# Expert loads of w_down paired, the loop body cut from ten items to five, and the activations transposed by sixteen small products

**Profiler page.** The page is one execution under the profiler, slowest core; times in us unless marked ns, Lnnn a source line. Parts: engine busy times, 40 slices in busy tenths (PEclk is TensorE's granted clock), DMA queues, the critical chain, the costliest instruction groups (busy, mean ns, idle before and its releaser), DMA issues.

```text
span 1180.3 us, 13665 instructions
## 1 busy us (share of the span) xinstructions
PE 1115.9 (95%) x5737; PEld 557.7 (47%) x5737; DVE 333.4 (28%) x609; ACT 258.6 (22%) x405; POOL 24.0 (2%) x64
## 2 busy tenths in 40 slices
PE   9999999999999999999999999899999899999987
PEld 8999888774333333433333333333333333333322
DVE  6786555762111111221111111111111111111112
ACT  6673447631111111111111111111111111111002
POOL 2002001000000000000000000000000000000000
PEclk9999999999999999999999999999999999999999
DMA  8744345789999999999999999999999999999995
GB/s 261 286 153 140 136 143 185 319 325 414 426 428 429 427 427 435 429 431 429 429 429 429 431 431 429 428 426 433 431 428 430 428 434 429 428 429 430 434 421 201
DMA packets 43267, 442.94 MB, mean 375 GB/s; under 512 B 6205, under 2 KB 8585, under 8 KB 24522
## 3 DMA queue, kind: packets, MB, share of 16 engines
q1 hardware_dynamic: 42746, 440.77, 89.4%
q0 software_dynamic: 464, 1.31, 0.3%
HBM read 441.02 MB, written 1.05 MB: 375 GB/s over the span
## 4 chain that ended last, share of the span: by engine, by line
PE 61%; DMA 33%; ACT 2%; DVE 2%; issue 1%; SPq 0%; DVEq 0%; ACTq 0%
PE bank L1688 33%; DMA ring<-in_w_gate_up_dram 20%; DMA xyqk<-in_w_gate_up_dram 10%; PE bank L1348 5%; PE bank L1349 5%; PE bank L1350 5%; PE bank L1790 3%; DMA spare_vz<-in_w_gate_up_dram 3%; PE bank L1681 3%; ACT conv L821 1%; PE bank L1752 1%; PE bank L1693 1%; PE bank L1746 1%; PE bank L1632 1%; DVE ringr L1065 1%
## 5 line engine op out<-in xcount | busy, mean ns | idle before, releaser
L1688 PE MATMUL bank<-ring,conv 128*64 128x512 f32 x1248 | 279.3, 596 | 11.1 <-ACT conv L821 8.6
L1224 DVE TENSOR_SCALAR conv<-bank 128x512 f32<-128x512 f32 x32 | 22.1, 692 | 687.8 <-PE bank L1688 687.8
L1688 PEld LDWEIGHTS bank<-ring,conv 128*64 128x64 f32 x1248 | 86.8, 137 | 181.3 <-issue 167.0
L1688 PE MATMUL bank<-ring,au 128*64 128x512 f32 x608 | 134.5, 594 | 16.8 <-DMA ring<-in_w_gate_up_dram 16.8
L813 ACT ACTIVATE conv<-conv 128x512 f32<-128x512 f32 x32 | 20.2, 630 | 470.5 <-DVE conv L1224 470.5
L1688 PE MATMUL bank<-spare_vz,conv 128*64 128x512 f32 x416 | 95.2, 605 | 5.7 <-ACT conv L821 2.7
L1348 PE MATMUL bank<-ringr 128*128 128x256 f32 (+1 forms) x304 | 97.5, 321 | 0.0
L1688 PEld LDWEIGHTS bank<-ring,au 128*64 128x64 f32 x608 | 42.6, 137 | 105.6 <-issue 79.9
L1688 PE MATMUL bank<-xyqk,conv 128*64 128x512 f32 x384 | 86.2, 596 | 3.3 <-ACT conv L821 2.7
L825 ACT ACTIVATE conv<-bank 128x512 f32<-128x512 f32 x31 | 18.5, 597 | 219.3 <-PE bank L1688 219.3
L885 DVE TENSOR_TENSOR ringr<-ring,ringr 128x2048 fp32r<-128x2048 f32 x25 | 57.5, 2298 | 15.2 <-ACT ringr L635 15.2
(11 more groups left out here) (311 smaller groups left out, 1138.2 us busy)
## 6 DMA issues: line engine op xcount, KB each, us to landing
ring<-in_w_gate_up_dram SPq DMA_DIRECT2D x29, 4096.0 KB, 39.7
ring<-in_w_down_dram SPq DMA_DIRECT2D x36, 2048.0 KB, 38.2
ring<-in_w_gate_up_dram SPq DMA_DIRECT2D x20, 2048.0 KB, 13.8
xyqk<-in_w_gate_up_dram SPq DMA_DIRECT2D x10, 4096.0 KB, 39.4
spare_vz<-in_w_gate_up_dram SPq DMA_DIRECT2D x9, 4096.0 KB, 38.9
ring<-in_w_in_dram SPq DMA_DIRECT2D x12, 2048.0 KB, 8.8
xyqk<-in_w_down_dram SPq DMA_DIRECT2D x12, 2048.0 KB, 37.7
spare_vz<-in_w_down_dram SPq DMA_DIRECT2D x12, 2048.0 KB, 38.3
```

What stands on the lines that cost most here:

```text
L1224: V.tensor_scalar(gmin, hg[:, :], LIMIT, None, ALU.min).then_inc(s_g, 1)
L1688: ins = mm(bank[hf * SL:(hf + 1) * SL, :], lhsT[hf], rhs[hf], start=start, stop=stop)
```

**Timings so far.**

- median of three runs: 1184.64 us (1182.16 to 1184.72)
- the profiled execution: 1182.07 us, its span 1180.3 us
- TensorE busy: 1115.9 us (95%), granted clock 0.995
- VectorE, ScalarE busy: 333.4 us (28%), 258.6 us (22%)
- moved by the DMA engines: 442.94 MB
- GB/s in slices 9 to 38 of 40: 414 to 435, then 421 in slice 39 and 201 in slice 40
- the chain that ended last: PE 61%, DMA 33%, ACT 2%, DVE 2%

**Computes.**

```python
def _moe(xn, w_router, b_router, w_gu, b_gu, w_dn, b_dn):      # 256 tokens, D_MODEL 1024, 32 experts, top 4
    logits = (xf @ w_router + b_router).astype(jnp.float32)
    top_val, top_idx = lax.top_k(logits, TOP_K)
    gates = jax.nn.softmax(top_val, axis=-1)
    ...
    def expert_block(args):                                    # once for each expert with its tokens
        tok, gate, e = args
        xb = xf[tok]
        hh = xb @ w_gu[e] + b_gu[e]                            # 1024 x 2048 float32
        g_h = jnp.minimum(hh[:, :D_FF], SWIGLU_LIMIT)
        u_h = jnp.clip(hh[:, D_FF:], -SWIGLU_LIMIT, SWIGLU_LIMIT)
        act = (u_h + 1.0) * (g_h * jax.nn.sigmoid(SWIGLU_ALPHA * g_h))
        out = act @ w_dn[e] + b_dn[e]                          # 1024 x 1024 float32
        return out * gate.astype(out.dtype)[:, None]

def reference(...):
    ...                                                        # input projection, SSD, mLSTM, w_out
    x = x + _moe(_rms_norm(x, norm_ffn_w[layer]), w_router[layer], ...)
    return _rms_norm(x, norm_final_w)
```

**Change tried.** The loop has five items and runs four times; a pass has three pairs of gathered tokens, of which the third holds one item, and the item that closes it does both gathers. Both chunks of w_down are one 4 MB load for items 8 to 29, and each partition holds eight consecutive rows of w_down, not four of each half. For the last two items the four chunks of w_gate_up are single 2 MB loads. The activations are transposed by sixteen products of 64x64 with the identity, and the bias product of an item stands ahead of them. The order of calls on VectorE follows the loop. Left out below are the code for further items and renamed parts of the load functions.

```diff
@@ -69,8 +69,10 @@
 NBUF = len(ORDER)
 FIRST, SECOND = 0, 1
 HEAD = 8
-CYCLE = 10
-LOOPS = 2
+CYCLE = 5
+LOOPS = 4
+LOOP_PAIRS = (CYCLE + 1) // 2
+PAIRS = HEAD // 2 + LOOP_PAIRS * LOOPS + (NE - HEAD - CYCLE * LOOPS) // 2
 SLOTW = 4096
 CW = SLOTW // KT
 UW = CW // 2
...
@@ -233,7 +235,7 @@
         Pg = x[:, 1, 768:1024].rearrange("p (t s) -> p t s", t=TT)
         PTg = x[:, 0, 768:1024].rearrange("p (t s) -> p t s", t=TT)
         PTg_last, actT_last, outS_last = Pm, XT[0], XT[1]
-        actw = act.rearrange("p (q r) -> p r q", q=4)
+        actw = act.rearrange("p (r c) -> p c r", r=8)
         posm, gall, mall = (tabs[:, n * TT * NV:(n + 1) * TT * NV].rearrange("p (t v) -> p t v", t=TT) for n in range(3))
         lg = sb("lg", [P, TT, NE])
         top = sb("top", [P, TT, 8])
...
@@ -328,10 +330,16 @@
 
         def pair_of(m):
 
-            return m // 2 if isinstance(m, int) else CYCLE // 2 * m[0] + (m[1] + HEAD) // 2
+            if isinstance(m, int):
+                return m // 2 if m < HEAD else PAIRS - (NE - m + 1) // 2
+            return LOOP_PAIRS * m[0] + HEAD // 2 + m[1] // 2
 
         def side(m):
-            return m % 2 if isinstance(m, int) else (m[1] + HEAD) % 2
+            return m % 2 if isinstance(m, int) else m[1] % 2
+
+        def closes_pair(m):
+
+            return side(m) == 1 or not isinstance(m, int) and m[1] == CYCLE - 1
 
         def number(m):
 
...
@@ -349,7 +357,7 @@
 
         def in_pair(k):
 
-            return CPE * HEAD <= k < CPE * (NE - 2) + 8 and (k % CPE < 4 or k >= CPE * (NE - 2))
+            return CPE * HEAD <= k < CPE * (NE - 2)
 
         def signal(m, c):
 
...
@@ -361,7 +369,7 @@
             k, b = ordinal(m, c), signal(m, c)
             count = sum(slot_of(g) == b for g in range(N_MIX)) + sum(n % NBUF == b for n in range(k + 1)
                                                                      if b % 2 == 0 or not in_pair(n))
-            return 16 * count if isinstance(m, int) else (2 if b % 2 else 6) * 16 * m[0] + 16 * count
+            return 16 * count if isinstance(m, int) else (0 if b % 2 else 3) * 16 * m[0] + 16 * count
 
         def over_fills(i, c):
 
...
@@ -403,7 +411,7 @@
         w_in_v = w_in[0].rearrange("(j p) n -> p j n", p=P)
         w_out_v = w_out[0].rearrange("(j p) n -> p j n", p=P)
         wgu_v = w_gate_up[0].rearrange("e (c p i) n -> e c p (i n)", c=2, i=4)
-        wdn_v = w_down[0].rearrange("e (h p q) n -> e h p (q n)", h=2, q=4)
+        wdn_v = w_down[0].rearrange("e (p r) n -> e p (r n)", r=8)
 
         block = ctx.enter_context(nc.Block())
 
...
@@ -489,7 +497,7 @@
 
                 buffer_released(m, c)
                 b, count = expert_buffer(m, c), len(pieces) + 1
-                src = wdn_v[m, c - 4, :, :]
+                src = wdn_v[m, :, (c - 4) * SLOTW:(c - 3) * SLOTW]
                 for q in range(count):
                     cols = slice(q * SLOTW // count, (q + 1) * SLOTW // count)
                     done = pieces[q] if q < count - 1 else full[b]
...
@@ -513,7 +521,8 @@
                 if c % 2 == 0:
                     buffer_released(m, c + 1)
                     q = ordinal(m, c) // 2 % (NBUF // 2)
-                    src = wgu_v[bass.ds(number(m), 1), c // 2, :, :].rearrange("e p n -> (e p) n")
+                    e = bass.ds(number(m), 1)
+                    src = (wgu_v[e, c // 2, :, :] if c < 4 else wdn_v[e, :, :]).rearrange("e p n -> (e p) n")
                     sp.dma_start(pairs[q], src).then_inc(full[signal(m, c)], 16)
 
             for m, c in ((1, 3), (1, 2), (0, 0), (0, 1), (1, 0), (0, 2), (0, 4), (0, 3), (0, 5), (1, 1), (1, 4), (1, 5)):
...
@@ -1226,8 +1235,8 @@
                 ve.wait_ge(s_sig, m + 1)
                 V.tensor_tensor(gsg, gmin, sig, ALU.mult).then_inc(s_gs, 1)
                 ve.wait_ge(s_gs, m + 1)
-                V.scalar_tensor_tensor(actw, ucl.rearrange("p (r q) -> p r q", q=4), 1.0,
-                                       gsg.rearrange("p (r q) -> p r q", q=4), ALU.add, ALU.mult).then_inc(s_act, 1)
+                V.scalar_tensor_tensor(actw, ucl.rearrange("p (c r) -> p c r", r=8), 1.0,
+                                       gsg.rearrange("p (c r) -> p c r", r=8), ALU.add, ALU.mult).then_inc(s_act, 1)
 
             add_h(0, 0)
             add_h(0, 1)
...
@@ -1266,19 +1275,29 @@
                 pick_bias(n + 1)
                 pick_gated(n + 1)
 
-            def main_pair(a, more):
-                swiglu(a * 2)
-                next_gated(a * 2)
-                swiglu(a * 2 + 1)
-                for g in range(2):
-                    ve.wait_ge(s_xg, a * 2 + 3 + g)
-                    gathered(g)
-                if more:
-                    pick((a * 2 + 4, a * 2 + 5))
-                next_gated(a * 2 + 1)
-            with ve.Fori(0, NE // 2 - 2) as a:
-                main_pair(a, True)
-            main_pair(NE // 2 - 2, False)
+            def item(n, following=None, picked=None):
+
+                swiglu(n)
+                if following is not None:
+                    for g in range(2):
+                        ve.wait_ge(s_xg, following * 2 + 1 + g)
+                        gathered(g)
+                if picked is not None:
+                    pick(picked)
+                next_gated(n)
+
+            with ve.Fori(0, HEAD // 2) as a:
+                item(a * 2)
+                item(a * 2 + 1, a + 1, (a * 2 + 4, a * 2 + 5))
+            with ve.Fori(0, LOOPS) as i:
+                n, p = i * CYCLE + HEAD, i * LOOP_PAIRS + HEAD // 2
+                item(n)
+                item(n + 1, p + 1, (n + 4, n + 4))
+                item(n + 2)
+                item(n + 3, p + 2, (n + 5, n + 6))
+                item(n + 4, p + 3, (n + 7, n + 8))
+            item(NE - 4)
+            item(NE - 3, PAIRS - 1)
             swiglu(NE - 2)
             next_gated(NE - 2)
             swiglu(NE - 1)
...
@@ -1746,20 +1765,24 @@
                     ins = E.transpose(bank[:, t * P:(t + 1) * P], Pg[:, t, :], ident[:, :])
                 ins.then_inc(s_pt, 1)
 
-            def transpose_act(n, bank):
-                pe.wait_ge(s_act, n + 1)
-                for q in range(4):
-                    ins = E.transpose(bank[:, q * P:(q + 1) * P], act[:, q * P:(q + 1) * P], ident[:, :])
-                ins.then_inc(s_atp, 1)
-
             def down_bias(n, bank):
                 pe.wait_ge(s_ptg, n + 1)
                 add_bias(bank, 2, True).then_inc(s_dnb, 1)
 
+            def transpose_act(n, bank, with_bias=False):
+                pe.wait_ge(s_act, n + 1)
+                if with_bias:
+                    down_bias(n, outb)
+                for f in range(8):
+                    cols = slice(f * SL, (f + 1) * SL)
+                    for hf in range(2):
+                        rows = slice(hf * SL, (hf + 1) * SL)
+                        ins = mm(bank[rows, cols], act[rows, cols], ident[rows, rows], start=True, stop=True)
+                ins.then_inc(s_atp, 1)
+
             def down_rows(n, f, weights, bank, lhs):
-                w, q, half = weights(4 + f // 4), f % 4, f // 4
-                lhsT = lhs[:, q * P + half * SL:q * P + (half + 1) * SL]
-                o = q * D
+                w, o = weights(4 + f // 4), f % 4 * D
+                lhsT = lhs[:, f * SL:(f + 1) * SL]
                 ins = column_tiles(bank, [lhsT] * 2, [w[:, o:o + 512], w[:, o + 512:o + 1024]], False, f == 7)
                 if f % 4 == 3:
                     ins.then_inc(used if f < 7 else s_dn, 1)
...
@@ -1807,11 +1830,12 @@
                             residual(1, c)
                     scatter(n - 1)
                 transpose_gates(n, outb)
-                if side(m) == 1:
+                if side(m) == 0:
+                    gather(pair_of(m) + 1, 0)
+                if closes_pair(m):
                     pe.wait_ge(s_ucl, n + 1)
-                gather(pair_of(m) + 1, side(m))
-                transpose_act(n, hg)
-                down_bias(n, outb)
+                    gather(pair_of(m) + 1, 1)
+                transpose_act(n, hg, with_bias=True)
                 down(n, weights, arrived)
 
             def last_items():
```

More of the change, by code:

```diff
@@ L501, in load_into @@
                 else:
-                    src = wdn_v[bass.ds(e, 1), c - 4, :, :].rearrange("e p n -> (e p) n")
+                    src = wdn_v[bass.ds(e, 1), :, (c - 4) * SLOTW:(c - 3) * SLOTW].rearrange("e p n -> (e p) n")
                 sp.dma_start(buffers[b], src).then_inc(full[b], 16)
@@ L1292, in _ @@
                     ve.wait_ge(s_sca, i + NE)
-                    ve.wait_ge(s_P, i + NE // 2)
+                    ve.wait_ge(s_P, i + PAIRS)
                     ve.wait_ge(s_Pg, i + NE)
@@ L1298, in _ @@
                     for g in range(2):
-                        ve.wait_ge(s_xg, i * 2 + NE + 1 + g)
+                        ve.wait_ge(s_xg, i * 2 + 2 * PAIRS + 1 + g)
                         gathered(g)
@@ L1857, in _ @@
                     for g in range(2):
```

(7 more changed lines are left out.)

**Effect.** The edit hardly moved the run time (-0.4%).

The changed kernel takes 1178.64 us (median of five runs, 1178.47 to 1179.94) against 1183.48 us for the kernel before, measured beside it (five runs, 1182.16 to 1184.72). The ratio is 0.996, with a 95% interval of 0.9947 to 0.9974, so it is 3 to 6 us faster. The forecast was 1185 us, with a range from 1179 to 1197 us.

The account below looks back on a forecast made before the run. The weights' stream and TensorE, with 33.6 us spare, were taken as nearly equal bounds. Added TensorE work of about 35 us against 33.6 us was a tie, so about no change, 1185 us, range 1179 to 1197 us.

Parts of the forecast that it names:

- two more boundaries: TensorE's loop: each further boundary costs the 2.49 us stall plus 1.7 us of slow first products; two more add 8 us.
- the change gives the stream the same bytes: Weights' stream: same bytes at about the same rate, so no more than 1 or 2 us from w_down's longer runs.
- The sixteen small products: TensorE, per item: sixteen 64x64 products replacing four transposes of 0.60 us cost 0.25 us more, 8 us over 30 items.
- The bias product with its place ahead: TensorE, per item: ahead of the transposes, no longer hidden by ScalarE's copy, it adds 0.36 to 0.47 us, 11 us over 30 items.
- the gathers: TensorE, fifth item of each loop pass: both gathers there mean four extra of 1.95 us, 8 us.
- The slower case: Small products at 0.6 us more per item make TensorE the bound, its excess giving 1196 us; chance of slower overall 0.41.
- The single last loads: Last gate/up pair: TensorE starts its first half early, gaining 3 to 4 us only if the stream still bounds; otherwise mostly lost.

**Why the prediction was wrong.**

The main cause of the measured gain: the time is set by the weights' stream to its end, and the change makes the stream faster and leaves less to do behind it, while the 28 us that it adds to TensorE in all fit into the 33.6 us in which TensorE had waited for loads. Undone one at a time in the changed kernel (1178.64 us), three parts cost: last gate/up loads in pairs again 3.5 us (1182.12 us), a loop of ten items again 3.4 us (1182.00 us), or 4.1 us with only TensorE's loop of ten (1182.73 us), and w_down in 2 MB loads 1.8 us (1180.41 us), each to within some 2 us. The sum, 8.7 us, is more than the 4.8 us gained. The added work of TensorE was not undone by itself, and the parts are not additive: the single last loads alone in the kernel before gave 1.8 us and not 3.5 us.

Point by point:

- **The step that failed: a loop boundary was priced at 4 us each, and two more boundaries at 8 us.** Before, the boundary had a stall of 2.49 us and sixteen slow products, 5.35 us against 3.65 us. The forecast took this as the price of any boundary. It was the price of a body too long to stay loaded: with TensorE's loop alone at ten items again the stall came back, 2.29 us. With five items TensorE's code is not fetched again: no stall at any boundary, no packet of code from 632 to 1068 us, and the old boundary's cost goes away too. The term of plus 8 us was minus 4 us, the 2.49 + 1.7 us of the one boundary of before. Another 1.7 us went beside it: before, a wait of 2.43 us for a load was followed by 32 slow products, 8.78 us and not 7.09 us, and the changed kernel has no such place. A wait of 2.56 us was not followed by slow ones:

```profile
743.53 7.09 PE L1688 MATMUL bank<-ring,au 128*64 128x512 f32 x32 [2.56 <-DMA ring<-in_w_gate_up_dram]
...
950.16 8.78 PE L1688 MATMUL bank<-xyqk,au 128*64 128x512 f32 x32 [2.43 <-DMA xyqk<-in_w_gate_up_dram]
```

- **The second step that failed: "the change gives the stream the same bytes", so the stream could gain no more than 1 or 2 us.** This held for w_down's longer runs, 1.8 us. It left out that code shares the DMA engines with the weights. While it is fetched through the loop, about half of the engines fall behind the others, and a load is landed only with its last engine. In the load of the second gate/up pair of item 29, an item near the end, the first and the last of 16 engines were 6.72 us apart before (1089.57 to 1096.30 us); in the changed kernel it was 3.79 us (1089.75 to 1093.54 us). So the pair came 2.76 us sooner.
- **The sixteen small products were sized too small, by some 9 us, and this hid behind the first step.** Forecast were 0.25 us more per item for them, 8 us in all; they took 1.15 us for 0.60 us, 0.55 us more, or 16 to 17 us. The bias product with its place ahead was forecast at 11 us and the gathers at 8 us, and both were about right. From the start of the gather to the first w_down product an item with one gather took 3.07 to 3.15 us before and 3.95 to 4.04 us after, 0.89 us more on average, or 27 us for 30 items where 19 us were forecast; without the small products 0.34 us of it are left, 10 us. Four double gathers add 1.8 us each, 7 us. Less the 4 and 1.7 us above, the sum is 28 us where the forecast had 35 us. TensorE's waits for loads fell from 33.6 to 6.9 us, by 26.7 us (it has none before 500 us in either kernel), which is close. So TensorE stayed just inside its idle time. These are a gather and the first w_down products before,

```profile
752.74 1.95 PE L1681 MATMUL bank<-x,xp 128*128 128x128 f32 x16
...
755.81 7.09 PE L1688 MATMUL bank<-xyqk,conv 128*64 128x512 f32 x32 [0.46 <-ACT conv L821]
```

and in the changed kernel:

```profile
786.90 1.95 PE L1700 MATMUL bank<-x,xp 128*128 128x128 f32 x16
...
790.85 10.52 PE L1707 MATMUL bank<-ring,conv 128*64 128x512 f32 x48 [0.70 <-ACT conv L830]
```

- **The slower case had nearly its condition and still didn't come.** The forecast said that at 0.6 us more per item for the small products the kernel would take 1196 us. They cost 0.55 us more, and it took 1178.64 us. The 8 us for boundaries that stood in that sum were missing, and 4 + 1.7 us more were given back. That the time goes up once the added work exceeds the idle time was right: with the sixteen products done twice, TensorE's waits for loads were gone and the kernel took 1210.46 us in its one run.
- **The single last loads were right in size**, 3 to 4 us forecast and 3.5 us measured, and right in the condition that the stream still be the bound. The forecast discounted them because it judged TensorE's idle time used up, and it was not.

The measured time lies 0.4 us below the forecast's range, since the first two steps erred to the same side. The mis-sized small products erred to the other side and brought the forecast nearer, which is luck.

How TensorE's clock goes with it: in the kernel before the granted clock was 1.00 up to the stall at 763 us and 0.99 across it, then 0.50 from 766 to 768 us (the level of 1.2 GHz) and 0.77 on average from 768 to 771 us, between that level and 2.4 GHz. In the changed kernel it was 1.00 throughout the same stretches. These are the rows of before (stretch; length; busy time of each engine; then clock, DMA share and GB/s):

```profile
763.00:766.00 3.00, 0.61 (x4) 0.34 (x6) 0.00 (x0) 1.82 (x2) 0.00 (x0) 0.99 0.92 393
766.00:768.00 2.00, 2.00 (x8) 0.53 (x6) 0.00 (x0) 0.00 (x0) 0.00 (x0) 0.50 1.03 442
768.00:771.00 3.00, 3.00 (x11) 0.94 (x8) 0.00 (x0) 0.00 (x0) 0.00 (x0) 0.77 0.91 382
```

and the same stretches of the changed kernel:

```profile
763.00:766.00 3.00, 2.85 (x14) 1.06 (x16) 0.46 (x2) 0.09 (x1) 0.00 (x0) 1.00 0.94 404
766.00:768.00 2.00, 2.00 (x12) 0.66 (x10) 0.00 (x0) 0.00 (x0) 0.00 (x0) 1.00 1.07 459
768.00:771.00 3.00, 3.00 (x18) 1.00 (x16) 0.00 (x0) 0.70 (x2) 0.00 (x0) 1.00 0.94 404
```

What stays open: which of the 16 engines carry the code, and whether they are the late ones, isn't known. That the packets of code cause the spread is read from their going together (the spread stands still while there are none, in the three kernels whose loop loads none), with one run that changed nothing but how TensorE's loop is rolled: it brought back the code loads, and with them a stall of 2.29 us. In that run the first engine kept its time (1089.76 against 1089.75 us) and the last was 4.57 us late, which a delayed start of the loads would not do. By 450 us the stream of the profiled run of before was 1.3 us ahead of the changed kernel's, for no reason found in the code; the medians don't rest on it.

**What to carry to other kernels.**

Where loads are the bound, look at the packets of the instruction queue inside the loop: a body short enough to stay loaded takes them away, and with them the stall at each boundary, the fall of the clock that can follow it, and the lag of some of the DMA engines. Price a loop boundary only for the body length at which it was seen. Near the end, load in pieces as small as the consumer's steps, but count the gain only up to the arrival of the load that follows.

**What the runs showed of the hardware.**

- A fetch of code costs the weights' stream more than its bytes. 0.33 MB of code in 400 us, 0.8 us at 430 GB/s, went with 0.72 MB less of weights, 1.7 us, and with a landing 4.57 us later at item 29, as the spread of the 16 engines grew from 3.66 to 8.19 us and didn't shrink again. A packet of 16 KB held an engine for 1.07 us with code and for 0.616 us with weights. Eight of the 16 engines landed 6.5 to 8.3 us after the first, which kept its time to 0.01 us.
- TensorE's body of five items stayed loaded with sixteen small products per item (no packet of code from 650 to 1050 us), and didn't with thirty-two (23 packets).
- Sixteen products of 64x64 took 1.15 us, 0.07 us each; doubling them added 0.93 us, 0.06 us each. Four transposes of 128x128 took 0.60 us.
- A stall of 2.49 us between products was followed by a granted clock of 0.50, and sixteen products took 5.35 us, not 3.65 us. A wait of 2.43 us for a load was followed by a clock of 0.55 on average from 950 to 953 us. Waits of 1.8 us, once in each item, left the clock at 1.00. The length of a gap alone doesn't decide it: a stall of 2.04 us was followed by a clock of 0.72, while a wait of 2.56 us and stalls of 2.61 and 2.23 us left it at 1.00.
